# Routed experts: list-driven gather of the chosen rows, scatter of each result row to its pair's place, result rows copied by ScalarE alone

## The chip, the cores and the metric

One Trainium2 chip, one of its cores. The metric is the device time of one execution in microseconds (us). A core has a matrix engine (TensorE, PE in the rows, with its weight loads as PEld), a vector engine (VectorE, DVE), an activation engine (ScalarE, ACT), a general engine (GpSimd, POOL) and a queue engine (SyncE, SP). All of them run on their own and wait for each other by semaphores; 16 DMA engines move data between HBM and the on-chip memories.

## The reference, cut to what matters

The program is three transformer layers on 512 tokens (the last two also on 256 context tokens in part). The change concerns the mixture-of-experts step of the last two layers. There each token picks two of 16 experts, each expert is a small gated network of width 256, and the two results are added with their weights:

```
scores = sigmoid(t @ router_w)
idx    = two experts of the best group            # TOP_K = 2, 16 experts in 4 groups
wts    = scores[idx] / sum(scores[idx])
y      = sum over the 2 chosen e of wts[e] * ((silu(t @ w_gate[e]) * (t @ w_up[e])) @ w_down[e])
y      = y + shared expert(t)
```

A token and one of its two experts are called a pair. The first of these layers has 768 tokens (1,536 pairs), the second 512 (1,024 pairs). On the reference's inputs the routing gives an expert 62 to 129 pairs in the first layer and 36 to 110 in the second (counted by running the reference's formulas).

## The kernel before, in words

The work on an MoE layer is three stages.

**MoeFront** (L2547) routes the tokens, computes the shared expert, and makes the lists. Every expert has one tile of 128 places; a pair's place in its expert's tile is its rank among that expert's pairs, so the pairs of an expert fill its tile from row 0 upwards. Pairs beyond 128 go to overflow tiles, of which there are always 11 in the first layer and 7 in the second, so 27 and 23 tiles are computed whatever the routing. `slot_token` (L2917) holds for each of the places the row of the token; a place that no pair has taken holds 0. GpSimd stores the token rows to `h_rows` in HBM (L2927) and starts the gathers of the first three tiles.

**SparseExperts** (L2938) runs over the tiles t. GpSimd gathers a tile's 128 rows of 4 KB from `h_rows` into one of three buffers (L3166, an indirect DMA driven by a column of `slot_token`). TensorE turns the rows (L3021, `tokens`), multiplies by gate and up weights in three passes (L3037, 24 matmuls, `gate_up`), multiplies the hidden values of the tile before by the down weights (L3059, 12 matmuls, `down`), and turns this tile's hidden values (L3046). The weights of a tile are three 1 MB items, which SyncE loads into a ring of six slots (L3635) as TensorE frees them (`weights_used`). Each item is rounded by ScalarE (L3002) and its rest is formed by VectorE (L3007). ScalarE also rounds the turned tokens (L3082), takes the sigmoid (L3089), and copies the hidden values (L3102). VectorE forms the tokens' rest (L3123), the gated product (L3132, L3134) and the hidden rest (L3146). The 128 x 1024 result rows of a tile lie in two PSUM banks; ScalarE copies the first half (L3096) and VectorE the second (L3142). Then GpSimd stores the tile to `y_rows` (L3176), in tile order, 128 rows always. On GpSimd's queue the gather of tile t+3 stands before the store of tile t-2. Each engine does its instructions in the order that they are written in the loops over t.

An item of an overflow tile is loaded from a place that SyncE reads from a list (`owner_i`); without pairs it is the shared expert's weights, so that the loads are made all the same.

**Combine** (L3191) gathers each token's two result rows from `y_rows` by `pair_slot` (L3216, 12 indirect DMAs in the first layer, 8 in the second), after the last store has landed. ScalarE weighs the first row (L3224), VectorE adds the second (L3231), TensorE turns the sums (L3256) and VectorE adds them to the residual (L3244).

## Time and profile before

| | us |
|---|---|
| median of 3 runs | 2980.38 |
| lowest and highest of the 3 | 2979.22, 4762.29 |
| the profiled execution | 2992.32 |
| its span on the core | 2990.5 |

The rows further down come from the profiled execution; times in them count from the start of its span. A row of a timeline has the start, the duration, the engine, the line, the operation with output and input, a count, and in brackets how long the engine had been idle and what ended that. A windows row has the busy time of each engine in a stretch, the granted TensorE clock (1.00 is 2.4 GHz), the mean busy share of the 16 DMA engines and what they moved. "Released by" is inferred from semaphores.

### The profile page before, as it was taken

Reading aid. Unit: us, or ns where it says so; the run is one execution under the profiler, and the core shown is the slowest. Engines: PE = TensorE matmul, PEld = TensorE weight load, DVE = VectorE, ACT = ScalarE, POOL = GpSimd, SP = SyncE. Lnnn points to the kernel's source line nnn. Section 1 sums busy time; section 2 is a strip of 40 time slices with the busy share of each in tenths; the row PEclk is TensorE's granted clock in tenths of the full one; section 3 lists DMA queues with packets and bytes.
Section 4 is the critical chain, followed back from the end, with each engine's and each line's share of the span. In section 5 each row is a group of like instructions: output and inputs, shape, how many; then the busy total and the mean of one; then the engine's idle time right before and its main releaser. Section 6 shows DMA issues by size and latency. Waiting matters only on the chain.

```text
span 2990.5 us, 55539 instructions
## 1 busy us (share of the span) xinstructions
PE 2587.5 (87%) x23248; PEld 2003.5 (67%) x23248; DVE 1742.7 (58%) x2676; ACT 1190.3 (40%) x1728; POOL 407.4 (14%) x447
## 2 busy tenths in 40 slices
PE   6979889999986889988888888889995879988995
PEld 5745467878764556865777757677775646766774
DVE  3655545444443554436677773489985265547996
ACT  2423333222232146233222222457764247545774
POOL 1010000000011020002434310212211030011221
PEclk9978979999998789996999989899997989989998
DMA  4247812222210000100000031189984200026996
GB/s 168 85 161 277 328 57 97 86 84 85 103 67 32 6 1 1 71 22 2 4 4 4 4 128 62 46 314 417 402 335 185 80 1 2 15 76 262 412 415 247
DMA packets 63819, 385.05 MB, mean 129 GB/s; under 512 B 7840, under 2 KB 7856, under 8 KB 27232
## 3 DMA queue, kind: packets, MB, share of 16 engines
q1 hardware_dynamic: 41792, 292.60, 25.5%
q0 software_dynamic: 21792, 89.08, 7.7%
q8 instruction: 177, 2.90, 0.4%
q14 instruction: 58, 0.48, 0.0%
HBM read 344.91 MB, written 36.70 MB: 128 GB/s over the span
## 4 chain that ended last, share of the span: by engine, by line
PE 72%; DVE 10%; DVEq 5%; ACT 3%; issue 3%; DMA 3%; POOL 1%; PEld 1%; PEldq 1%; ACTq 1%; POOLq 0%; SPq 0%
PE psum L427 14%; PE psum L631 12%; PE psum L3037 9%; PE psum L2121 4%; PE psum L1171 4%; PE psum L3059 4%; PE psum L1190 3%; PE psum L1181 2%; PE psum L1811 2%; PE psum L2683 2%; PE psum L1717 2%; PE psum L409 2%; DMA weight_slots<-in_weights 2%; DVEq L2302 1%; PE psum L1029 1%
## 5 line engine op out<-in xcount | busy, mean ns | idle before, releaser
L427 PE MATMUL psum<-arena_r 128*128 128x512 f32 (+1 forms) x976 | 312.4, 361 | 4.3 <-DVE weight_slots_r L453 4.2
L631 PE MATMUL psum<-arena_r 128*128 128x512 f32 x704 | 250.8, 397 | 10.8 <-issue 3.9
L427 PE MATMUL psum<-arena_r,weight_slots_r 128*128 128x512 f32 (+1 forms) x696 | 249.0, 358 | 0.0
L448 ACT ACTIVATE arena_r<-weight_slots 128x1024 fp32r<-128x1024 f32 x73 | 76.5, 1058 | 335.3 <-PE psum L427 251.0
L2121 PE MATMUL psum<-x_t 64*64 64x64 f32 x5376 | 181.8, 221 | 31.9 <-DVEq L2302 15.0
L631 PE MATMUL psum<-arena_r,weight_slots_r 128*128 128x512 f32 x528 | 209.1, 396 | 0.0
L427 PEld LDWEIGHTS psum<-arena_r 128*128 128x128 f32 x976 | 179.2, 190 | 35.7 <-issue 4.3
L2121 PEld LDWEIGHTS psum<-x_t 64*64 64x64 f32 x5376 | 167.7, 135 | 43.8 <-DVEq L2302 19.8
L427 PE MATMUL psum<-h_t_r,arena_r 128*128 128x512 f32 (+1 forms) x528 | 192.3, 364 | 0.0
L3007 DVE TENSOR_TENSOR weight_slots_r<-weight_slots,arena_r 128x2048 fp32r<-128x2048 f32 x78 | 177.8, 2287 | 12.3 <-ACT arena_r L3002 11.8
L3007 DVE TENSOR_TENSOR weight_slots_r<-weight_slots,h_t_r 128x2048 fp32r<-128x2048 f32 x72 | 164.1, 2286 | 15.1 <-ACT h_t_r L3002 14.7
L631 PEld LDWEIGHTS psum<-arena_r 128*128 128x128 f32 x704 | 133.8, 190 | 45.6 <-issue 13.5
L3002 ACT ACTIVATE arena_r<-weight_slots 128x2048 fp32r<-128x2048 f32 x78 | 149.0, 1915 | 36.9 <-DMA weight_slots<-in_weights 36.6
L1255 DVE TENSOR_REDUCE stat<-psum 128x1 f32<-128x768 f32 (+1 forms) x112 | 98.8, 882 | 108.9 <-PE psum L1171 108.7
L3037 PE MATMUL psum<-weight_slots_r,arena_r 128*128 128x512 f32 x400 | 158.6, 397 | 0.0
L3002 ACT ACTIVATE h_t_r<-weight_slots 128x2048 fp32r<-128x2048 f32 x72 | 137.8, 1917 | 36.3 <-DMA weight_slots<-in_weights 36.0
L3037 PE MATMUL psum<-arena_r 128*128 128x512 f32 x416 | 134.3, 404 | 15.7 <-issue 15.2
L427 PEld LDWEIGHTS psum<-arena_r,weight_slots_r 128*128 128x128 f32 x696 | 131.7, 189 | 20.5
L631 PE MATMUL psum<-h_t_r,arena_r 128*128 128x512 f32 x352 | 140.4, 399 | 0.0
L3037 PE MATMUL psum<-h_t_r,arena_r 128*128 128x512 f32 x384 | 122.5, 400 | 9.1 <-issue 9.0
L1171 PE MATMUL psum<-arena 64*128 64x384 f32 (+2 forms) x416 | 122.0, 535 | 8.6 <-POOL arena L1221 4.9
L2231 ACT ACTIVATE x_t<-psum 128x256 f32<-128x256 f32 x120 | 46.1, 384 | 185.2 <-PE psum L2121 184.1
(456 smaller groups left out, 5531.3 us busy)
## 6 DMA issues: line engine op xcount, KB each, us to landing
weight_slots<-in_weights SPq DMA_DIRECT2D x277, 1024.0 KB, 7.1
y_rows<-arena POOLq DMA_DIRECT2D x50, 512.0 KB, 7.8
h_rows<-arena POOLq DMA_DIRECT2D x10, 512.0 KB, 2.9
x_keep<-x_t POOLq DMA_DIRECT2D x1, 3072.0 KB, 9.0
x_t<-x_keep POOLq DMA_DIRECT2D x1, 3072.0 KB, 14.8
x_t<-in_x POOLq DMA_DIRECT2D x1, 2048.0 KB, 9.8
out_x<-x_t SPq DMA_DIRECT2D x1, 2048.0 KB, 7.2
arena<-in_toe POOLq DMA_DIRECT2D x1, 1792.0 KB, 7.1
```

Source lines behind the costliest of these rows:

```text
L409: last = self.nc.tensor.matmul(self.bank(n), w[:, kt, :], self.operand(part, kt, a, b), start=(kt == order[0] and i == 0), stop=(kt == ord ...
L427: last = self.nc.tensor.matmul(self.bank(n), w[:, kt, :], self.operand(part, kt, a, b), start=(i == 0), stop=(i == len(passes) - 1))
L448: self.nc.scalar.activation(self.w_hi[:, t % 2], self.tile_weights(self.kern.slots, t), ACT.Copy).then_inc(self.rounded[0], 1)
L631: last = nc.tensor.matmul(bank, w(p, k), x(q, k), start=(k == j == 0), stop=(k == n - 1 and j == 2))
L1171: last = t_.matmul(s[:, r, a:b], q, key[:, a:b], start=True, stop=True)
L1190: last = t_.matmul(self.out_bank()[64 * e:64 * e + 64, :], self.units[u][2](i), self.probs_t[:, u % 4, i * P:(i + 1) * P], start=(i == 0), ...
L1255: v.reduce_max(kern.row_max[:, par], self.score_bank(u), mybir.AxisListType.XY)
L2121: last = t.matmul(self.by_token(out, c - 2 * g, e, d), self.by_token(lhs, c, e, d), self.by_token(rhs, c, e, d), start=start, stop=stop)
L3002: self.nc.scalar.activation(self.weights(item)[0], x, ACT.Copy).then_inc(self.rounded[0], 1)
L3007: self.nc.vector.tensor_tensor(out=self.kern.slots_r[:, slot, :], in0=self.kern.slots[:, slot, :], in1=hi.bitcast(F32), op=ALU.subtract).t ...
L3037: last = nc.tensor.matmul(ps[t % 2], x[:, t % 2, kt * P:(kt + 1) * P], w[:, k, :], start=(kt == 0 and i == 0), stop=(kt == KT - 1 and i == 2))
L3059: last = nc.tensor.matmul(ps[5 + half], x[:, t % 2, k * P:(k + 1) * P], w[:, k, half * 512:(half + 1) * 512], start=(k == 0 and i == 0), s ...
```

## The change

The lists now hold pair numbers. The number of a pair is 128 j + p for the j-th group of 128 and row p; a place that no pair has taken gets a number out of range. `slot_token` is formed from it by subtracting the token count for the second half of the pairs. The indirect DMAs carry a bound, and a row whose number is beyond it is neither read nor written. The result rows of a tile are written to the places of their pairs in `y_rows` by an indirect DMA (instead of a plain one), so Combine reads `y_rows` in order with plain DMAs. Three token buffers are cleared once ahead of the first gather, since rows that are not gathered keep what was there. Both halves of the result rows are copied by ScalarE. The constants of the lists and the size of `y_rows` follow; PE's work is the same.

```diff
         dve.wait_ge(self.listed[0], self.listed[1] + 1)
-        v.tensor_copy(m.slot_token, ps[4][:, 0:m.tiles])
+        listed = ps[4][:, 0:m.tiles]
+        second, pair, token = self.gt[:, 0:m.tiles], self.gt[:, 32:32 + m.tiles], self.gt[:, 64:64 + m.tiles]
+        v.tensor_scalar(second, listed, float(n * P - NO_ROW), float(n * P), ALU.is_ge, ALU.mult)
+        v.tensor_scalar(pair, listed, float(NO_ROW), None, ALU.add)
+        dve.drain()
+        v.tensor_tensor(out=token, in0=pair, in1=second, op=ALU.subtract)
+        v.tensor_copy(m.slot_pair, pair)
+        dve.drain()
+        v.tensor_copy(m.slot_token, token)
         dve.drain().then_inc(self.slots_known[0], 1)
...
         pool.wait_ge(self.gu[0], self.gu[1] + 2 * len(self.segs))
+        for t in range(3):
+            self.nc.gpsimd.memset(self.experts.tok[:, t, :], 0.0)
+        pool.drain()
         for t in range(3):
             self.experts.gather(pool, t)
...
-        def rows_out(t):
-            act.wait_ge(self.down[0], self.down[1] + 2 * t + 1)
+        def rows_out(t, half):
+            act.wait_ge(self.down[0], self.down[1] + 2 * t + 1 + half)
...
-            nc.scalar.activation(self.y[:, t % 2, 0:512], ps[5], ACT.Copy).then_inc(self.y_act[0], 1)
+            nc.scalar.activation(self.y[:, t % 2, half * 512:(half + 1) * 512], ps[5 + half], ACT.Copy).then_inc(
+                self.rows_out[half][0], 1)
...
             if t >= 1:
-                rows_out(t - 1)
+                rows_out(t - 1, 0)
             hidden(t)
+            if t >= 1:
+                rows_out(t - 1, 1)
             if t + 1 < T:
                 self.round_item(act, self.dn_item[t])
...
-        def rows_out(t):
-            dve.wait_ge(self.down[0], self.down[1] + 2 * t + 2)
...
-            nc.vector.tensor_copy(self.y[:, t % 2, 512:1024], ps[6]).then_inc(self.y_dve[0], 1)
...
-                                bass.IndirectOffsetOnAxis(ap=self.m.slot_token[:, t:t + 1], axis=0)).then_inc(
-                                    self.landed[t % 3][0], 16)
+                                bass.IndirectOffsetOnAxis(ap=self.m.slot_token[:, t:t + 1], axis=0),
+                                bounds_check=self.m.n * P - 1, oob_is_err=False).then_inc(self.landed[t % 3][0], 16)
...
-            pool.dma_start(A["y_rows"][t * P:(t + 1) * P, :], self.y[:, t % 2, :]).then_inc(self.stored[t % 2][0], 16)
+            pool.indirect_dma_start(A["y_rows"], bass.IndirectOffsetOnAxis(ap=self.m.slot_pair[:, t:t + 1], axis=0),
+                                    self.y[:, t % 2, :], None, bounds_check=2 * self.m.n * P - 1,
+                                    oob_is_err=False).then_inc(self.stored[t % 2][0], 16)
...
-                pool.indirect_dma_start(self.rows[:, j, i, :], None, self.kern.A["y_rows"],
-                                        bass.IndirectOffsetOnAxis(ap=self.m.pair_slot[:, j * self.n + i:j * self.n + i + 1],
-                                                                  axis=0)).then_inc(self.landed[i][0], 16)
+                row = (j * self.n + i) * P
+                pool.dma_start(self.rows[:, j, i, :], self.kern.A["y_rows"][row:row + P, :]).then_inc(self.landed[i][0], 16)
```

On ScalarE one tile in the middle of the first MoE layer reads as follows before (`weight_slots` are the ring's slots, `arena` and `h_t` the on-chip work areas):

```order
L3002 ACTIVATE h_t_r<-weight_slots 128x2048 x2
L3089 ACTIVATE arena<-psum 128x256
L3082 ACTIVATE arena_r<-psum 128x1024
L3002 ACTIVATE arena_r<-weight_slots 128x2048
L3096 ACTIVATE arena<-psum 128x512
L3102 ACTIVATE arena_r<-psum 128x256
```

and now, with the same work under new line numbers (the weights are rounded on L3017):

```order
L3017 ACTIVATE h_t_r<-weight_slots 128x2048 x2
L3104 ACTIVATE arena<-psum 128x256
L3097 ACTIVATE arena_r<-psum 128x1024
L3017 ACTIVATE arena_r<-weight_slots 128x2048
L3111 ACTIVATE arena<-psum 128x512
L3118 ACTIVATE arena_r<-psum 128x256
L3111 ACTIVATE arena<-psum 128x512
```

The second copy of 128 x 512 stands behind the copy of the hidden values and ahead of the two roundings that open the next tile. VectorE loses its copy L3142 between the second weight rest and the hidden rest, and keeps the order of the others.

On GpSimd the first MoE layer has, before, from the stores of the token rows to the loop over tiles:

```order
L2927 DMA h_rows<-arena 128x1024 x6
L3166 DMA arena<-h_rows,arena 128x1024 x6
L3176 DMA y_rows<-arena 128x1024
L3166 DMA arena<-h_rows,arena 128x1024
L3176 DMA y_rows<-arena 128x1024
```

and now:

```order
L2939 DMA h_rows<-arena 128x1024 x6
L2947 MEMSET arena 128x1024 x3
L3175 DMA arena<-h_rows,arena 128x1024 x6
L3185 DMA y_rows<-arena 1536x1024
L3175 DMA arena<-h_rows,arena 128x1024
L3185 DMA y_rows<-arena 1536x1024
```

The three clears stand between the wait for the lists and the first gathers. The stores keep their places between the gathers, and their target is now the whole of `y_rows`.

## Rows read from the trace of the kernel before

**Rows 1.** Page, parts 1 and 2: busy time by engine; DMA share in 40 slices.
```profile
PE 2587.5 (87%) x23248; PEld 2003.5 (67%) x23248; DVE 1742.7 (58%) x2676; ACT 1190.3 (40%) x1728; POOL 407.4 (14%) x447
...
DMA  4247812222210000100000031189984200026996
```

**Rows 2.** Windows: stretch, length, PE, PEld, DVE, ACT, POOL busy, PE clock, DMA share, GB/s.
```profile
2000.00:2050.00 50.00, 48.09 (x229) 38.33 (x227) 47.92 (x42) 38.64 (x36) 11.92 (x11) 1.00 1.01 419
```

**Rows 3.** DMA view of 2000 to 2100 us: all packets, then GpSimd's queue.
```profile
DMA packets 7158, 41.79 MB, mean 418 GB/s; under 512 B 800, under 2 KB 800, under 8 KB 3321
...
q0 software_dynamic: 2840, 10.33, 25.4%
```

**Rows 4.** PE timeline: first gate_up matmuls of some tiles, in both MoE layers.
```profile
1991.39 0.70 PE L3037 MATMUL psum<-arena_r 128*128 128x512 f32 x2
...
2092.94 0.47 PE L3037 MATMUL psum<-arena_r 128*128 128x512 f32 x1 [0.75 <-issue]
...
2135.01 0.47 PE L3037 MATMUL psum<-arena_r 128*128 128x512 f32 x1 [0.74 <-issue]
...
2144.50 0.47 PE L3037 MATMUL psum<-h_t_r,arena_r 128*128 128x512 f32 x1
...
2227.14 0.47 PE L3037 MATMUL psum<-h_t_r,arena_r 128*128 128x512 f32 x1
...
2749.10 0.47 PE L3037 MATMUL psum<-arena_r 128*128 128x512 f32 x1
...
2851.33 0.47 PE L3037 MATMUL psum<-arena_r 128*128 128x512 f32 x1 [0.70 <-issue]
...
2941.28 0.47 PE L3037 MATMUL psum<-h_t_r,arena_r 128*128 128x512 f32 x1
```

**Rows 5.** Groups by line and shape, 1960 to 2240 us: count, busy us, mean ns, idle before.
```profile
L3007 DVE TENSOR_TENSOR weight_slots_r<-weight_slots,arena_r 128x2048 fp32r<-128x2048 f32 x40 | 91.2, 2287 | 7.6 <-ACT arena_r L3002 7.3
...
L3002 ACT ACTIVATE arena_r<-weight_slots 128x2048 fp32r<-128x2048 f32 x40 | 76.5, 1916 | 21.5 <-DMA weight_slots<-in_weights 21.2
...
L3142 DVE COPY arena<-psum 128x512 f32<-128x512 f32 x26 | 17.8, 684 | 0.1
L3096 ACT ACTIVATE arena<-psum 128x512 f32<-128x512 f32 x27 | 15.8, 586 | 3.2 <-PE psum L3059 3.2
L3176 POOL DMA_DIRECT2D y_rows<-arena x26 | 14.8, 569 | 141.3 <-DVE arena L3142 141.3
...
```

**Rows 6.** Tile view of h_rows: GpSimd's duration per gather, min/median/max ns.
```profile
L3166 POOL DMA_INDIRECT arena<-h_rows,arena x50: 942/1644/3027, 1940.9 to 2908.1; - x50
```

**Rows 7.** Timelines of Combine: first gather, first and last weighing, last adds; both layers.
```profile
2244.61 0.99 POOL L3216 DMA_INDIRECT arena<-y_rows,arena  x1 [2.62 <-DMA y_rows<-arena]
...
2251.31 1.15 ACT L3224 ACTIVATE arena<-arena 128x1024 f32<-128x1024 f32 x1 [11.89 <-DMA arena<-y_rows,arena]
...
2265.89 1.15 ACT L3224 ACTIVATE arena<-arena 128x1024 f32<-128x1024 f32 x1 [2.57 <-DMA arena<-y_rows,arena]
...
2268.28 6.35 DVE L3244 SCALAR_TENSOR_TENSOR x_t<-psum,mod_all,x_t 128x256 f32<-128x256 f32 x16
...
2958.76 0.99 POOL L3216 DMA_INDIRECT arena<-y_rows,arena  x1 [2.85 <-DMA y_rows<-arena]
...
2976.33 6.35 DVE L3244 SCALAR_TENSOR_TENSOR x_t<-psum,mod_all,x_t 128x256 f32<-128x256 f32 x16
```

**Rows 8.** DMA view of 1880 to 1915 us: plain transfers alone on the DMA engines.
```profile
h_rows<-arena POOLq DMA_DIRECT2D x6, 512.0 KB, 2.9
```

**Rows 9.** GpSimd's timeline: two stores of token rows back to back.
```profile
1888.64 1.23 POOL L2927 DMA_DIRECT2D h_rows<-arena  x2 [8.50 <-ACT arena L2751]
```

**Rows 10.** A clear by GpSimd; second MoE layer: first gather, first turn of gathered rows.
```profile
L2005 POOL MEMSET h_t<- 128x3072 f32 x1 | 2.7, 2680 | 0.0
...
2703.88 1.01 POOL L3166 DMA_INDIRECT arena<-h_rows,arena  x1 [27.94 <-DVEq L2918]
...
2715.53 1.08 PE psum L3021 x8
```

More of the change, by code:

```diff
@@ L2526, in __init__ @@
         self.slot_token = self.take(k, self.tiles).bitcast(U32)
+        self.slot_pair = self.take(k, self.tiles).bitcast(U32)
         self.pair_slot = self.take(k, 2 * n).bitcast(U32)
@@ L2537, in __init__ @@
         self.thresholds, self.jump0, self.first_slot = view["thresholds"], view["jump0"], view["first_slot"]
-        self.tile_slot, self.overflow_no, self.token = view["tile_slot"], view["overflow_no"], view[f"token_{n}"]
+        self.tile_slot, self.overflow_no, self.pair = view["tile_slot"], view["overflow_no"], view[f"pair_{n}"]
         self.row_bufs = k.part(18432, 2, D)
@@ L2901, in vector @@
            spread(self.tile, "j s", "j s", [2 * n, m.tiles], s=1), ALU.is_equal)
-        tt(self.tile_token, self.tile_token, spread(m.token, "j s", "j s", [2 * n, m.tiles], s=1), ALU.mult)
+        tt(self.tile_token, self.tile_token, spread(m.pair, "j s", "j s", [2 * n, m.tiles], s=1), ALU.mult)
         dve.drain().then_inc(self.matched[0], 1)
@@ L2975, in __init__ @@
         self.down = self.count("rows_down", 2 * T)
-        self.y_act, self.y_dve = self.count("rows_out_act", T), self.count("rows_out_dve", T)
+        self.rows_out = [self.count(f"rows_out_{half}", T) for half in (0, 1)]
         self.stored = [self.count(f"rows_out_stored_{i}", 16 * len(range(i, T, 2))) for i in (0, 1)]
@@ L3053, in down @@
             pe.wait_ge(self.hid[0], self.hid[1] + t + 1)
-            for half, copied in ((0, self.y_act), (1, self.y_dve)):
+            for half, copied in enumerate(self.rows_out):
                 if t >= 1:
@@ L3135, in hidden @@
                                     op=ALU.mult).then_inc(self.made[0], 1)
-        def rows_out(t):
-            dve.wait_ge(self.down[0], self.down[1] + 2 * t + 2)
-            if t >= 2:
-                s, base = self.stored[t % 2]
-                dve.wait_ge(s, base + 16 * (t // 2))
-            nc.vector.tensor_copy(self.y[:, t % 2, 512:1024], ps[6]).then_inc(self.y_dve[0], 1)
         def hidden_rest(t):
@@ L3155, in vector @@
                 self.rest_item(dve, self.gu_item[t + 1] + 1)
-            if t >= 1:
-                rows_out(t - 1)
             hidden_rest(t)
@@ L3160, in vector @@
                 self.rest_item(dve, self.dn_item[t])
-        rows_out(T - 1)
     def gather(self, pool, t):
@@ L3173, in store @@
         def store(t):
-            pool.wait_ge(self.y_act[0], self.y_act[1] + t + 1)
-            pool.wait_ge(self.y_dve[0], self.y_dve[1] + t + 1)
-            pool.dma_start(A["y_rows"][t * P:(t + 1) * P, :], self.y[:, t % 2, :]).then_inc(self.stored[t % 2][0], 16)
+            for copied in self.rows_out:
+                pool.wait_ge(copied[0], copied[1] + t + 1)
+            pool.indirect_dma_start(A["y_rows"], bass.IndirectOffsetOnAxis(ap=self.m.slot_pair[:, t:t + 1], axis=0),
+                                    self.y[:, t % 2, :], None, bounds_check=2 * self.m.n * P - 1,
+                                    oob_is_err=False).then_inc(self.stored[t % 2][0], 16)
         for t in range(T):
@@ L3767, in moe_consts @@
              row(np.tril(np.ones((N_EXP, N_EXP)), -1)), row(P * np.arange(1, 6)), row(N_EXP - 1 - e), row(P * e),
-             row(P * np.arange(27)), row(np.arange(11)), p + P * (np.arange(12)[None, :] % 6), p + P * (np.arange(8)[None, :] % 4)]
+             row(P * np.arange(27)), row(np.arange(11)), p + P * np.arange(12)[None, :] - NO_ROW,
+             p + P * np.arange(8)[None, :] - NO_ROW]
     return np.concatenate([np.asarray(x, np.float32) for x in parts], axis=1)
@@ L3955 @@
     A["h_rows"] = nc.dram_tensor("h_rows", [ALLTOK, D], F32, kind="Internal").ap()
-    A["y_rows"] = nc.dram_tensor("y_rows", [27 * P, D], F32, kind="Internal").ap()
+    A["y_rows"] = nc.dram_tensor("y_rows", [2 * ALLTOK, D], F32, kind="Internal").ap()
     out = nc.dram_tensor("out_x", [P, KT, SEQ], F32, kind="ExternalOutput").ap()
```

6 lines of the change are left out of this document (4 added, 2 removed).

## The prediction

> **What bounds the kernel now.** I read the page first. TensorE is busy for 87% of the span, but the DMA share shows two stretches at 9 tenths and more, about slices 26 to 30 and 36 to 39 [rows 1]. These are the two MoE layers, the only part that the change touches, so the question is what sets their pace. The windows view of 50 us from the middle of the first shows everything near its limit at once: TensorE 48.1 us, VectorE 47.9, ScalarE 38.6, DMA share 1.01 at 419 GB/s, full clock [rows 2]. An expert tile takes about 10 us there, so these are some 9.6, 9.6 and 7.7 us of work per tile.
>
> Which of them is first? The DMA view gives 41.79 MB in 100 us [rows 3]. A tile moves three weight items of 1 MiB (3.15 MB), 128 gathered rows and 128 stored rows of 4 KB (0.52 MB each): 4.19 MB, or 10.03 us at 418 GB/s. The first matmuls of gate_up give the pace in fact. In the first layer tiles 3 to 13 start at 1991.39 and 2092.94, 10.16 us per tile; tiles 13 to 26 run to 2227.14, 10.32 us. In the second layer tiles 3, 13 and 22 start at 2749.10, 2851.33 and 2941.28, which gives 10.22 and 9.99 us. The shortest step shown is 2135.01 to 2144.50, 9.49 us: so long is a tile when TensorE waits for nothing [rows 4]. So the DMA engines are first, at 10.03, with VectorE and TensorE some 0.5 us behind. Every gain in the tile loop lies between 10.2 and 9.5, whatever is taken off.
>
> **VectorE's copy goes to ScalarE.** VectorE loses 0.68 us per tile and comes to 8.9; ScalarE gains 0.59 and comes to 8.3 [rows 2, 5]. While the DMA engines set 10.03, that alone is worth nothing. It counts once they are relieved: VectorE's 9.6 then no longer stands in the way of 9.5. On ScalarE the new copy stands ahead of the two roundings that open the next tile (1.92 us each), and behind them VectorE waits for the rounded weights. The cover is ScalarE's idle time, of which 21.5 us stands before half of its roundings in 27 tiles, ended by weights that landed [rows 5]. I take 9.6 for a tile that is relieved of the DMA limit, 0.1 above the shortest step.
>
> **Rows left out, tiles without pairs.** The first layer has 16 expert tiles and 11 overflow tiles. No expert has more than 129 pairs, so one overflow tile gets a row and ten get none; in the second layer all seven are empty. Their rows are neither gathered nor stored, only the weights are loaded: 3.15 MB, 7.5 us at 418 GB/s, well below 9.6. Gathers run three tiles ahead and stores two behind, so the relief comes gradually from the step of tile 13 on. From there I take 9.6. First layer: 13 steps, 134.2 us now and 124.8 then, 9.4 gained. Second layer: 9 steps, 89.95 now and 86.4 then, 3.55 gained. Together 13.0 us [rows 4].
>
> **Rows left out, tiles with pairs.** Here a tile has 96 chosen rows in the mean of the first layer and 64 in the second, and the trace shows no transfer with rows left out. One end is that time goes with bytes: 3.93 and 3.67 MB, 9.4 and 8.8 us, so that 9.6 to 9.65 is reached; 10 steps of 101.55 and 102.23 us become 96.5 each, 10.8 gained. The other end is that nothing goes: the chosen rows of a tile are its lowest rows, since a pair's place is its rank, and an expert with 36 pairs or more has the lowest quarter of its tile full. A weight item has landed only when the last of 16 DMA engines has done its part. If an engine always serves the same few rows, the engines of the low rows carry as much as today and the pace stays at their 10.03. The row nearest to a full set of low rows is the present pace, so I take this end: 10.05 per step, the 0.1 to 0.17 above it being jitter that VectorE's new slack takes up. That is 1.05 and 1.7 us, 2.8 together [rows 3, 4].
>
> The Trainium skill ("DMA: Bandwidth & Descriptors", section "The descriptor swizzle") says which engine writes which partitions in a 128-partition transfer: groups of four, the lower 64 partitions all on the first eight engines. By it 64 chosen rows would leave eight engines as full as before and eight with weights alone, which speaks against this part of the change; the sum would be the one with 2.8. No row here shows it for a list-driven transfer.
>
> **Stores by list.** GpSimd prepares two list-driven transfers per tile. One takes 1.64 us in the median, 3.03 at most, against 0.57 for a plain store [rows 5, 6]. Two make 3.3 us, at worst 6.1, in a tile of 9.6: hidden. A store is released by ScalarE's second copy and has two tiles' time until its buffer is used again. The last store of a layer lies open: 0.4 us more to prepare, against a tile without rows that has nothing to move. I take zero, with 1 us to either side per layer.
>
> **Combine reads in order.** Now, in the first layer, the first gather starts at 2244.61, the first pair of rows is weighed at 2251.31, the last at 2265.89, and the last adds end at 2268.28 + 6.35: 30.0 us. In the second it is 2958.76 to 2976.33 + 6.35, 23.9 us [rows 7]. A plain 0.52 MB transfer alone lands in 2.9 us, of which 1.25 are bytes at 418 GB/s, so 1.65 is fixed; two are issued in 1.23 us, faster than they are moved [rows 8, 9]. The first pair (1.05 MB, 2.5 us) then lands 4.2 us after the first issue, the others 2.5 us apart, the sixth at 16.8. Behind it are the weighing (1.15), the joining (1.28 in the same kind of step, an estimate from the weighing's 1.15 and its 1,024 columns) and 16 adds (6.35). VectorE does the first two pairs' adds (3.2) between joining 4, which ends at 14.1, and joining 5: that makes 17.3, two joinings to 19.9, 16 adds to 26.2. With four pairs: 14.1 + 6.35 = 20.5. So 3.8 and 3.4 us go, 7.2 together. If reading in order is no faster than by list, the gain is nothing; more than this can hardly go, since VectorE is then busy almost throughout.
>
> **What is added ahead of the first tile.** Three clears of 1,024 columns: 3,072 columns took 2.68 us. In the second layer the first gather starts at 2703.88 and its rows are first turned at 2715.53, 11.7 us later [rows 10]; TensorE is on the shared expert until then, and that is the cover. So zero; without it 2.7 us per layer. VectorE gets four more operations on 27 columns ahead of its first adds, from zero to 0.3 us each (a copy of 512 columns takes 0.68 [rows 5]); most fall into its wait for TensorE. I take 0.25 us per layer, 0.5 in all.
>
> **Sum.** 13.0 + 2.8 + 7.2 - 0.5 = 22.5 us less. The profiled execution takes 2992.3 us, 1.8 more than its span, and would take 2969.8. The median of the runs shown is 2980.4, 11.9 below the profiled one; I take the same difference from it: 2957.9, and forecast 2958.
>
> **Rivals.**
> 1. *Bytes decide, on all engines alike.* Then the tiles with pairs give 10.8 instead of 2.8: 30.5 less, 2950. For it: the DMA limit is seen as a rate over all engines. Against it: chosen rows crowd at the low end.
> 2. *A row left out costs as much as one moved,* so that the change does not relieve the transfers. All steps stay near 10.05 to 10.1: 2.8 in the tiles with pairs, 2.9 in the first layer's last 13 steps, nothing in the second's, 7.2 in Combine: 12.4 less, 2968. For it: the pace per packet is all that the trace shows. Against it: nothing has to cross to HBM.
> 3. *ScalarE becomes the bound.* Its 8.3 us stand in a queue behind weights that may land late, and VectorE's rests and TensorE wait behind it. With 10.0 in the last steps, 4.2 goes in the first layer there and nothing in the second: 13.7 less, 2967. For it: the idle 21.5 us before its roundings [rows 5]. Against it: 1.3 us of slack per tile at 9.6.
> 4. *GpSimd becomes the bound: slower.* If a transfer with a list and a bound takes it more than 4.8 us, two exceed 9.6 and GpSimd sets the step. At 6 us each the 42 steps counted above (428 us) become 504, 76 more, with 7 gained in Combine: 3049. From about 5.8 us each it is 2% slower. Against it: 3.03 us is the longest seen [rows 6].
>
> **How the numbers follow.** Forecast 0.42; rival 1 0.28; rivals 2 and 3 0.1 each; rival 4 0.06; more than 38 us less 0.04. The forecast's own range is 2951 to 2964 (1 us per layer at the last stores, Combine less by half). With rival 1 and its lower bound (9.5 everywhere, some 8 us more) it reaches down to 2942, with rivals 2 and 3 and half of Combine up to 2977. Over 2% is about 60 us, about what a measurement of this kernel can tell from no change. Faster by that would need steps below 9.5: 0.02. Slower by that is rival 4 beyond 5.8 us: 0.04. Within 2%: 0.94.
>
> **What would show it.** Right: steps of 9.5 to 9.7 from tile 13 on and of about 10.05 before; packets of GpSimd's queue down by more than half; last weighing some 17 us after Combine's first issue. Wrong: steps below 9.8 in tiles 3 to 13 (rival 1); above 9.9 in the last tiles with DMA share 1.0 (rival 2) or with ScalarE never idle (rival 3); list-driven transfers over 4 us on GpSimd (rival 4).

## The result and the profile after

The changed kernel takes 2969.28 us in the median of 10 runs, the kernel before 2980.37 beside it: a ratio of 0.9966 [0.9954, 0.9978], 11.1 us faster. The forecast was 2958, 22.5 us less; its range of 2942 to 2977 holds the result, but only half of the gain is there. In a second measurement, beside other runs of before, the ratio was 0.9947 [0.9929, 0.9965], 16.0 us faster. The run of 4762.29 us of the kernel before is a slow one, and the ratios leave such runs out.

The page of the changed kernel, parts 1 to 3, of which the lines answer to [rows 1]:

```profile
PE 2571.6 (87%) x23248; PEld 1999.5 (67%) x23248; DVE 1716.5 (58%) x2634; ACT 1211.1 (41%) x1778; POOL 419.7 (14%) x453
...
DMA  4247812222221000100000031179964200016995
...
DMA packets 63820, 353.63 MB, mean 119 GB/s; under 512 B 15520, under 2 KB 15536, under 8 KB 27232
...
q0 software_dynamic: 21792, 57.65, 5.2%
```

and the same two DMA lines of the kernel before:

```profile
DMA packets 63819, 385.05 MB, mean 129 GB/s; under 512 B 7840, under 2 KB 7856, under 8 KB 27232
...
q0 software_dynamic: 21792, 89.08, 7.7%
```

The rows without a pair are indeed not moved: 31.4 MB are gone, all from GpSimd's queue. But that queue has as many packets as before, and 7,680 more of them are small. That is the number of rows left out: 50 tiles of 128 rows, less 2,560 pairs, in the gather and again in the store. A row that the bound skips is still a packet.

The pace of the tiles, as in [rows 4]: first matmuls of gate_up of tiles 3, 13, 26 of the first MoE layer and 0, 3, 13, 22 of the second (PE's timeline after):

```profile
1977.28 0.47 PE L3052 MATMUL psum<-arena_r 128*128 128x512 f32 x1
...
2079.33 0.47 PE L3052 MATMUL psum<-arena_r 128*128 128x512 f32 x1
...
2204.52 0.48 PE L3052 MATMUL psum<-h_t_r,arena_r 128*128 128x512 f32 x1
...
2695.83 0.77 PE L3052 MATMUL psum<-arena_r 128*128 128x512 f32 x1 [2.60 <-issue]
...
2728.30 0.47 PE L3052 MATMUL psum<-arena_r 128*128 128x512 f32 x1
...
2831.92 0.47 PE L3052 MATMUL psum<-arena_r 128*128 128x512 f32 x1 [0.74 <-issue]
...
2919.85 0.47 PE L3052 MATMUL psum<-h_t_r,arena_r 128*128 128x512 f32 x1
```

The tiles without pairs (13 to 26, 13 to 22) now take 9.63 and 9.77 us each. Those with pairs (3 to 13) take 10.21 and 10.36, no less than before. The windows view of these four stretches (columns as in [rows 2]) says what the DMA engines did there:

```profile
1977.30:2079.30 102.00, 97.47 (x460) 77.58 (x460) 90.16 (x71) 82.46 (x81) 28.66 (x20) 1.00 0.98 383
2088.90:2204.50 115.60, 115.19 (x554) 93.40 (x553) 108.05 (x84) 97.12 (x96) 22.91 (x21) 1.00 0.90 343
2728.30:2831.90 103.60, 97.59 (x461) 77.49 (x461) 90.45 (x71) 82.41 (x81) 29.98 (x20) 1.00 0.94 358
2841.00:2920.00 79.00, 77.78 (x373) 62.65 (x372) 72.81 (x58) 65.69 (x66) 16.26 (x13) 1.00 0.89 336
```

The tiles with pairs of the kernel before, first and second layer, read

```profile
1991.40:2092.90 101.50, 97.50 (x460) 77.64 (x460) 95.20 (x81) 78.32 (x72) 25.41 (x20) 1.00 1.01 416
2749.10:2851.30 102.20, 97.08 (x460) 77.47 (x460) 95.22 (x81) 77.78 (x72) 26.09 (x20) 1.00 1.01 413
```

In the second and fourth line of after TensorE is busy almost throughout; the DMA engines have room. In the first and third the engines are not full either, in the mean: 0.98 and 0.94, at 383 and 358 GB/s instead of 416 and 413. Yet TensorE idles 4 to 6 us, and the tiles gain nothing. A mean of 16 engines below 1 with a pace that does not move is what crowding on some of them would look like.

The start of the second layer, as in [rows 10]. GpSimd's timeline after:

```profile
2676.26 2.74 POOL L2947 MEMSET arena<- 128x1024 f32 x3 [27.95 <-DVEq L2930]
2680.21 2.33 POOL L3175 DMA_INDIRECT arena<-h_rows,arena  x1 [1.21 <-issue]
2682.84 1.03 POOL L3175 DMA_INDIRECT arena<-h_rows,arena  x1 [0.30 <-issue]
2684.18 2.47 POOL L3175 DMA_INDIRECT arena<-h_rows,arena  x1 [0.30 <-issue]
```

and the chain of waits there:

```profile
2681.05 10.01 POOLq L135
...
2691.30 1.94 PE psum L3036 x8
```

TensorE's first turn of gathered rows stands in the waits view (us in total, times, longest) as

```profile
PE psum L3036 <- POOLq L135: 4.3, 1, 4.3
```

It waits 4.3 us for GpSimd. Line 135 is where an engine reports the end of its stage. Before, the same wait was 0.9 us and was ended by VectorE. The last transfer that GpSimd issues ahead of that report is the third gather, and the DMA view of its issue gives its landing 6.7 us later, at 2690.9, 0.4 ahead of the turn:

```profile
arena<-h_rows,arena POOLq DMA_INDIRECT x1, 6.7
```

The first tile's own rows landed 5.5 us after 2680.21 by the same view, so it was not for these.

Combine, as in [rows 7]: first issue, first and last weighing, last adds in the first layer, then first issue and last adds in the second (timelines after):

```profile
2221.39 6.36 POOL L3228 DMA_DIRECT2D arena<-y_rows  x12 [1.41 <-DMA y_rows<-arena]
2226.43 1.15 ACT L3234 ACTIVATE arena<-arena 128x1024 f32<-128x1024 f32 x1 [8.26 <-DMA arena<-y_rows]
...
2239.77 1.15 ACT L3234 ACTIVATE arena<-arena 128x1024 f32<-128x1024 f32 x1 [1.32 <-DMA arena<-y_rows]
...
2242.72 6.35 DVE L3254 SCALAR_TENSOR_TENSOR x_t<-psum,mod_all,x_t 128x256 f32<-128x256 f32 x16
...
2936.71 4.27 POOL L3228 DMA_DIRECT2D arena<-y_rows  x8 [1.42 <-DMA y_rows<-arena]
...
2952.54 6.35 DVE L3254 SCALAR_TENSOR_TENSOR x_t<-psum,mod_all,x_t 128x256 f32<-128x256 f32 x16
```

From first issue to the end of the adds it is now 27.7 and 22.2 us, against 30.0 and 23.9: 4.0 us less in both together.

**Where the time went.** The profiled execution of before stands 14.0 us behind that of after when the first MoE layer begins. Of the change only the first layer's lists and clears run ahead of that point, and a second profile of before (below) does not show it: there the layer begins within 4 us of the changed kernel's. So the stages are compared by themselves. Means of two profiles of each kernel, us; a layer's end runs from the last tile's gate_up to the next layer's first matmul or the end of the span:

| stage | before | after | difference | forecast |
|---|---|---|---|---|
| tiles without pairs, 13 + 9 steps | 134.5 + 90.5 | 126.0 + 87.2 | -11.9 | -13.0 |
| tiles with pairs, 10 + 10 steps | 101.7 + 102.1 | 102.2 + 103.9 | +2.3 | -2.8 |
| ends with Combine | 48.7 + 49.4 | 45.5 + 46.8 | -5.8 | -7.2 |
| second layer, front and first 3 steps | 4.6 + 29.9 | 8.2 + 31.2 | +4.9 | +0.5 |
| sum | | | -10.5 | -22.5 |

The sum agrees with the 11.1 us of the first measurement; the second gave 16.0. The 12 us that are missing are 5.1 in the tiles with pairs, 4.4 at the second layer's start, 1.4 in the ends and 1.1 in the tiles without pairs. (Of the 5.8 us in the ends Combine has 4.0; 1.2 more lies in the last tiles, ahead of its first issue.)

### The profile page after: what moved, and what is told of

Same layout as the page of the kernel before. It is cut to its first block, busy times and chain, and to the rows that moved or that the text cites. A ratio compares the mean times of both kernels' runs of the same rounds, so it can differ in the third digit from the quotient of the medians.

```text
span 2966.7 us, 55659 instructions
## 1 busy us (share of the span) xinstructions
PE 2571.6 (87%) x23248; PEld 1999.5 (67%) x23248; DVE 1716.5 (58%) x2634; ACT 1211.1 (41%) x1778; POOL 419.7 (14%) x453
## 3 DMA queue, kind: packets, MB, share of 16 engines
q0 software_dynamic: 21792, 57.65, 5.2%
## 4 chain that ended last, share of the span: by engine, by line
PE 71%; DVE 10%; DVEq 5%; ACT 4%; issue 3%; DMA 3%; POOL 1%; PEld 1%; PEldq 1%; POOLq 1%; ACTq 1%; SPq 0%
PE psum L427 15%; PE psum L631 13%; PE psum L3052 9%; PE psum L2121 4%; PE psum L1171 4%; PE psum L3074 4%; PE psum L1190 3%; PE psum L1181 2%; PE psum L1811 2%; PE psum L2687 2%; PE psum L409 2%; PE psum L1717 2%; DMA weight_slots<-in_weights 2%; DVEq L2302 1%; PE psum L1029 1%
## 5 line engine op out<-in xcount | busy, mean ns | idle before, releaser
L631 PE MATMUL psum<-arena_r 128*128 128x512 f32 x704 | 250.8, 397 | 10.9 <-issue 4.0
L2121 PE MATMUL psum<-x_t 64*64 64x64 f32 x5376 | 180.8, 220 | 32.3 <-DVEq L2302 15.2
L631 PEld LDWEIGHTS psum<-arena_r 128*128 128x128 f32 x704 | 133.8, 190 | 45.5 <-issue 13.6
L3017 ACT ACTIVATE arena_r<-weight_slots 128x2048 fp32r<-128x2048 f32 x78 | 148.5, 1920 | 18.0 <-DMA weight_slots<-in_weights 17.8
L427 PEld LDWEIGHTS psum<-arena_r,weight_slots_r 128*128 128x128 f32 x696 | 131.7, 189 | 20.5
L3017 ACT ACTIVATE h_t_r<-weight_slots 128x2048 fp32r<-128x2048 f32 x72 | 136.9, 1921 | 17.2 <-DMA weight_slots<-in_weights 16.8
```

Of the source, the lines that this page charges most:

```text
L427: last = self.nc.tensor.matmul(self.bank(n), w[:, kt, :], self.operand(part, kt, a, b), start=(i == 0), stop=(i == len(passes) - 1))
L631: last = nc.tensor.matmul(bank, w(p, k), x(q, k), start=(k == j == 0), stop=(k == n - 1 and j == 2))
L2121: last = t.matmul(self.by_token(out, c - 2 * g, e, d), self.by_token(lhs, c, e, d), self.by_token(rhs, c, e, d), start=start, stop=stop)
L3017: self.nc.scalar.activation(self.weights(item)[0], x, ACT.Copy).then_inc(self.rounded[0], 1)
```

## The experiments

Two theories stood after the first profile. **Crowding**: the chosen rows of a tile are its lowest, a few DMA engines serve them all, and a weight item lands with the slowest engine. Its rival: the packets of the rows left out cost what was saved, wherever the rows stand. **Clears**: the wait at the second layer's start comes from the clears and from what stands between them and the end of GpSimd's stage. Its rivals: first rows that land late, or chance. The table has what all kernels showed, us (front: from the last matmul of the layer's fore part to the first gate_up; the steps as above); the text takes them one by one.

| kernel | ratio to before | tiles 3-13, layers 1, 2 | 13-26, 13-22 | front, layer 2 |
|---|---|---|---|---|
| before, two profiles | | 101.6, 102.2; 101.9, 101.9 | 134.2, 90.0; 134.8, 91.1 | 4.60; 4.60 |
| after, two profiles | 0.9966; 0.9947 | 102.1, 103.6; 102.4, 104.2 | 125.2, 87.9; 126.8, 86.4 | 8.84; 7.60 |
| spread | 0.9912 | 99.8, 97.4 | 125.0, 86.7 | 6.25 |
| spread8 | 0.9933 | 103.1, 100.3 | 127.5, 87.7 | 11.06 |
| noclear | 0.9918 | 102.8, 103.3 | 126.5, 90.2 | 4.60 |
| dvecopy | 0.9942 | 100.8, 101.7 | 126.9, 87.9 | 7.29 |
| actcopy_alone | 0.9983 | 102.6, 102.4 | 131.7, 92.2 | 4.60 |
| gather_all | 0.9982 | 100.7, 100.2 | 130.6, 92.3 | 8.51 |
| spread_earlyclear | 0.9925 | 98.6, 97.9 | 126.0, 87.4 | 4.60 |
| onegather | 0.9942 | 102.2, 103.4 | 125.2, 87.7 | 4.60 |
| spread_onegather | 0.9924 | 99.0, 97.9 | 124.8, 86.7 | 4.60 |

Spread, spread8, noclear and dvecopy were measured together, as were after again, spread_earlyclear, actcopy_alone and gather_all, and the last two with the second profile of before.

**before_again**: how far a stage repeats.

> The kernel before, unchanged, for a second profile: how far the lengths of its stages repeat. Theory: the stages of the MoE layers repeat within 2 us (first layer's steps of tiles 3 to 13 and 13 to 26 at 101.5 and 132 to 134, second layer's 102.2 and 90 to 92, front of the second layer 4.6, Combine stages the same), and the 14 us that lay ahead of the first MoE layer in the first profile do not repeat: the layer's first gate_up stands some 10 us or more before 1961.6. Rival: the first profile is typical and the changed kernel is 14 us ahead before its MoE layers begin.

The first gate_up stands at 1944.10 instead of 1961.56, so the 14 us ahead of the first MoE layer were that one execution's. Within the layers the stages repeat to 1.2 us. Over all kernels that should not differ there, the ten steps of a stretch scatter by 1 to 2 us, and once the nine steps by nearly 4 (90.2 in noclear beside 86.4 to 87.9): a difference of 5 is one, a difference of 1 is none.

**spread**: the rank of a pair in its expert gets a row so that sixteen pairs in turn fall on sixteen groups of four rows; all else as in the changed kernel.

```diff
+LANES = (np.arange(P) % 4 + 4 * (np.arange(P) // 32 % 2)) * 16 + 8 * (np.arange(P) // 64) + np.arange(P) // 4 % 8
...
-    parts = [p < q, np.ones((P, P)), row(np.arange(P)), row(np.tril(np.ones((4, 4)), -1)),
+    parts = [p < q, np.ones((P, P)), row(LANES), row(np.tril(np.ones((4, 4)), -1)),
```

> The changed kernel with one constant changed: the pairs of an expert fill its tile not from row 0 upwards but in an order that takes one row from each of 16 groups in turn (groups of four neighbouring rows and the four rows 32 further on, lower 64 rows first). Theory 1, crowding: the 16 DMA engines each serve a fixed such group, so the low rows kept eight of them as full as before; now the load goes with the rows, the steps of tiles 3 to 13 fall from 10.2 and 10.36 us to 9.6 to 9.8 in both layers, 8 to 14 us less than the changed kernel, about 2957 us. Theory 2, ScalarE's queue holds the step: steps and time stay within 2 us of the changed kernel. Theory 3, a row left out costs a packet whatever its place: the same, no change.

**spread8**: the same place in the code, but neighbouring ranks 8 rows apart, sixteen in a round, so that a tile is filled evenly from end to end.

```diff
+LANES = np.arange(P) % 8 * 16 + np.arange(P) // 8
```

> The changed kernel with the same constant changed in another way: consecutive pairs go 8 rows apart, so that each block of eight neighbouring rows gets one pair in 16. If an engine serves eight neighbouring rows, this spreads the load and the steps of tiles 3 to 13 fall to 9.6 to 9.8, and the other order of this call crowds. If it serves groups of four and the four rows 32 further on, 64 pairs lie on every second engine, as full as before, so steps stay at 10.1 to 10.4 and the time within 3 us of the changed kernel. Theories 2 and 3: no change with either order.

Spread has a ratio of 0.9912 [0.9898, 0.9926], spread8 0.9933 [0.9917, 0.9950]. In the second layer, where the tiles have 64 pairs in the mean, the ten steps of spread (first fence, PE's timeline, tiles 3 and 13) and of spread8 (second fence) are

```profile
2724.22 0.47 PE L3052 MATMUL psum<-arena_r 128*128 128x512 f32 x1
...
2821.57 0.48 PE L3052 MATMUL psum<-arena_r 128*128 128x512 f32 x1
```

```profile
2732.43 0.47 PE L3052 MATMUL psum<-arena_r 128*128 128x512 f32 x1
...
2832.72 0.47 PE L3052 MATMUL psum<-arena_r 128*128 128x512 f32 x1 [0.74 <-issue]
```

97.35 and 100.29 us, against 103.6 and 104.2 in the two profiles of the changed kernel. At 9.74 each, spread's tiles with pairs cost hardly more than those without; 9 of these 10 steps lie between 9.45 and 9.74. In the windows view that stretch of spread reads

```profile
2724.20:2821.60 97.40, 96.18 (x461) 77.76 (x461) 89.73 (x70) 80.98 (x81) 23.68 (x20) 1.00 0.97 375
```

About as many bytes go (375 GB/s for 97.4 us, 358 for 103.6) in 6 us less, and TensorE is idle for 1.2 us of it instead of 6. ScalarE's wait for weights that have not landed falls with it. The waits view of the ten steps in the second layer, for the kernel before, the changed kernel and spread in turn (one line for each of two work areas; us in total, times, longest), has

```profile
ACT arena_r L3002 <- DMA weight_slots<-in_weights: 9.4, 9, 1.6
ACT h_t_r L3002 <- DMA weight_slots<-in_weights: 9.0, 7, 1.9
```

```profile
ACT arena_r L3017 <- DMA weight_slots<-in_weights: 8.3, 8, 1.5
ACT h_t_r L3017 <- DMA weight_slots<-in_weights: 7.3, 10, 1.3
```

```profile
ACT h_t_r L3017 <- DMA weight_slots<-in_weights: 1.9, 3, 1.4
ACT arena_r L3017 <- DMA weight_slots<-in_weights: 0.3, 1, 0.3
```

18.4, 15.6 and 2.2 us. The traces also hold, for each weight item, the sixteen times at which the DMA engines reported their parts. In these ten steps the last report comes 3.2 us behind the first before the change (median of some 30 items, in both profiles), 4.5 and 4.9 us in the changed kernel, and 2.3 to 2.8 in the three kernels with spread's rows. So the engines are further apart in the changed kernel than before, and closer together where the rows are dealt out.

Which rows hold the pairs decides; the packets of the rows left out are the same in number in the changed kernel, spread and spread8, so they are not what held the tiles back. (Whether the engine is what is full, or the part of the on-chip memory that holds its rows, these runs do not tell apart.) Two more kernels with spread's rows (below) give 97.9 and 97.9. The first layer, with 96 pairs in the mean and so less to spread, goes from 102.1 and 102.4 to 99.8, 98.6 and 99.0: less than the 9.6 to 9.8 per step that were expected in both layers.

The Trainium skill ("DMA: Bandwidth & Descriptors", section "The descriptor swizzle") has each of the sixteen engines write eight given partitions, two runs of four that lie 32 apart. By that map the changed kernel has engines with all eight rows in every tile of 36 pairs or more, spread gives each engine one row in sixteen, and spread8 uses every second engine first, so that it loads its fullest less than the changed kernel only in tiles of up to 52 pairs. The trace agrees for these list-driven transfers: by the inputs, of the second layer's tiles 3 to 12 five have 36 to 48 pairs, and spread8 takes back about half of spread's gain there (100.3, between 103.9 and 97.4); of the first layer's none has under 62, and spread8 gains nothing (103.1).

**noclear**: the three clears and their drain left out, so that rows without a pair hold what was there.

```diff
-        for t in range(3):
-            self.nc.gpsimd.memset(self.experts.tok[:, t, :], 0.0)
-        pool.drain()
```

> The changed kernel without the three clears and the drain behind them ahead of the first gathers; rows that are not gathered keep what the stage before left. Theory 1, the clears delay GpSimd's end of the stage, for which TensorE waits: in the second MoE layer the first turn comes 3 to 4 us earlier, TensorE's clock does not fall as far, and the first two steps lose their extra 2.6 us, so 4 to 7 us less in all, about 2964 us; the first MoE layer is unchanged, since the shared expert still runs there. Rival: list-driven transfers with a bound are themselves slow to prepare, so that the start stays late and less than 2 us goes.

Ratio 0.9918 [0.9905, 0.9931]. The front of the second layer is 4.60 us again, as before the change, and the first three steps take 29.7. Without the clears the wait is gone. That does not say yet how 4 us of work under a cover of 11.7 comes to light.

**onegather**: the clears as they are, but only the first of the three early gathers ahead of the end of GpSimd's stage.

```diff
-        for t in range(3):
-            self.experts.gather(pool, t)
+        self.experts.gather(pool, 0)
...
+        for t in (1, 2):
+            self.gather(pool, t)
         for t in range(T):
```

> The changed kernel with all three clears where they are, but only the first tile's gather ahead of the end of GpSimd's stage; the second and third go behind it. Theory (TensorE waits for GpSimd's end of stage, which lasts until the last gather ahead of it has landed): the front of the second layer falls from 7.6 to 8.8 us to 4.6 to 5.3, as if there were no clears; about 3 us faster than the changed kernel, ratio 0.992 to 0.995. Rival (TensorE waits for the clears and for the first tile's own rows): the front stays above 7 us and nothing is gained.

The waits view and GpSimd's timeline of onegather at that place:

```profile
PE psum L3035 <- DVEq L135: 0.9, 1, 0.9
```

```profile
2671.15 2.74 POOL L2947 MEMSET arena<- 128x1024 f32 x3 [27.93 <-DVEq L2930]
2675.10 2.32 POOL L3174 DMA_INDIRECT arena<-h_rows,arena  x1 [1.21 <-issue]
2683.58 1.04 POOL L3174 DMA_INDIRECT arena<-h_rows,arena  x1 [6.17 <-DVEq L135]
```

TensorE waits 0.9 us, for VectorE as before the change, and the front is 4.60, with all three clears in place. So neither the clears nor the first tile's rows are what TensorE waits for, but the end of GpSimd's stage, and this lasts until the last gather ahead of it has landed. The clears matter by making that gather late. The ratio is 0.9942 [0.9929, 0.9956]; against the changed kernel's two, the 3 to 4 us of the stage can't be told from the runs' scatter, only from the stage itself.

**dvecopy** puts the second copy back on VectorE (the lines of the change that move it, undone); **actcopy_alone** moves the copy in the kernel before and leaves out the rest of the change.

> The changed kernel with the second half of the result rows copied by VectorE again, at its old place. Theory 1, the DMA engines set the steps with pairs: those stay at 10.1 to 10.4; in the tiles without pairs VectorE's 9.6 us of work are back, so their steps go from 9.64 and 9.77 to 9.7 to 9.9, 0 to 4 us more than the changed kernel. Theory 2, ScalarE's queue sets the steps with pairs: they fall to 10.0 or less and the time falls by 3 us or more.

> The kernel before with the second half of each result row copied by ScalarE, and nothing else of the change. Theory: worth nothing within 3 us either way (ratio 0.999 to 1.001), as the changed kernel with the copy back on VectorE differed little. Rival (VectorE's turn bounds the steps, so the copy carries part of the gain): steps of the tiles with pairs fall from 10.2 to 9.9, 5 us or more faster, ratio under 0.998.

Dvecopy has 0.9942 [0.9925, 0.9959], just below the changed kernel's two ratios, and the same pace in the tiles without pairs to 2 us; its steps with pairs, 100.8 and 101.7, lie 1.3 to 2.5 us below the changed kernel's, at the edge of the scatter. Actcopy_alone has 0.9983 [0.9966, 1.0000], and its steps with pairs are at 102.6 and 102.4 as before. The copy is worth nothing that these runs can tell from zero, by itself or in company.

**gather_all**: every place is gathered, one without a pair reading the last row; the store still leaves rows out.

```diff
-        v.tensor_copy(m.slot_token, token)
+        v.tensor_scalar(m.slot_token, token, float(n * P - 1), None, ALU.min)
```

> The changed kernel, but a place without a pair reads the last row (every row is gathered); the scatter still skips. Theory (the bytes of gather and store count alike): the tiles without pairs go halfway back, first layer's thirteen steps from 125.2 to about 129.5 us, second's nine from 87.9 to 89, so 4 to 6 us slower than the changed kernel. Rival 1 (the gather's skipped bytes carry all): thirteen steps back at 134 and nine at 90, 11 us slower. Rival 2 (the stores carry all): no slower.

The tiles 13 and 26 of its first layer (PE's timeline):

```profile
2081.32 0.47 PE L3052 MATMUL psum<-arena_r 128*128 128x512 f32 x1 [0.69 <-issue]
...
2211.91 0.48 PE L3052 MATMUL psum<-h_t_r,arena_r 128*128 128x512 f32 x1
```

130.6 us, halfway back, as bytes that count alike in gather and store would have it. The second layer's nine steps are at 92.3, all the way back, as rival 1 has it, and so is the time, 11 us slower in the median than the changed kernel measured with it (ratios 0.9982 [0.9963, 1.0001] and 0.9947): no rival is settled by this run. What it adds is a surprise: the tiles with pairs are faster when all rows are gathered (100.7 and 100.2 us) than when the lowest alone are (means 102.2 and 103.9). In the second layer the 100.2 lies below all five profiles with every chosen row at the low end (101.7 to 104.2), in the first the 100.7 is level with the lowest of them (100.8 to 102.8). That fits no count of bytes, and a pace set by the fullest engine alone would make them equal. What goes with it is the spread of the engines' reports: 3.2 us in the second layer with all rows gathered, 4.5 and 4.9 with the lowest alone; ScalarE waits 8.9 us for weights there, not 15.6. Why leaving rows of the gather out costs time there stays open.

**spread_earlyclear** has spread's rows, and the clears moved ahead of the wait for the lists; **spread_onegather** has spread's rows and onegather's edit.

```diff
-        pool.wait_ge(self.slots_known[0], self.slots_known[1] + 1)
         pool.wait_ge(self.gu[0], self.gu[1] + 2 * len(self.segs))
         for t in range(3):
             self.nc.gpsimd.memset(self.experts.tok[:, t, :], 0.0)
         pool.drain()
+        pool.wait_ge(self.slots_known[0], self.slots_known[1] + 1)
```

> Consecutive pairs on all sixteen engines, and the three clears moved ahead of the wait for the lists, into time in which GpSimd waits (27.95 us at the second layer). Theory: both losses go: second layer front 4.6 us and first three steps 29.8 (as without clears), steps with pairs 97.4 us for ten (as with the spread rows), so 4 us under the spread version: ratio 0.988 to 0.991. Rival (the second layer's loss at its start is a matter of when the gathers land beside the weights, not of the clears): front 6 to 7 us and first steps 32, ratio 0.991 to 0.993.

> The same with the pairs spread over all engines. Theory: the two gains add: front 4.6 to 5.3, ten steps of tiles 3 to 13 at 98 to 100 in the first layer and 97.4 in the second; ratio 0.988 to 0.991, level with the version that spreads and clears early (2952.9 beside 2977.5). Rival (the spread version's first profiles were lucky): second layer's ten steps above 100, ratio above 0.993.

> The changed kernel once more, beside the others of this group. In the profiles so far the change gains 9.0 us in the first MoE layer's thirteen tiles without pairs, 2.0 in the second's nine, 2.3 and 1.7 in the Combines, and loses 6.8 us at the second layer's start (front 4.60 to 8.84, first three steps 29.90 to 32.47), 0.5 and 1.4 in the tiles with pairs; that sums to 6.3 us, where the medians gave 11.1. Theory: the ratio lies in 0.995 to 0.998 again, and the second layer's start shows a wait of TensorE for GpSimd of 2 to 7 us again. Rival: the first measurement was off, and beside the same runs of before it stands with the version without clears at 0.992.

The changed kernel once more (after_again) has a ratio of 0.9947, just below the 0.995 to 0.998 expected, and the wait of TensorE for GpSimd is there again, 3.6 us; the rival's 0.992 is outside its interval.

Spread_earlyclear takes 2952.88 us in the median beside 2961.49 of the changed kernel (after_again) and 2977.52 of before; spread_onegather 2952.21 beside 2979.34 of before. Both fronts are 4.60, and both keep spread's steps, so the two gains add in the stages. The ratios, 0.9925 [0.9902, 0.9947] and 0.9924 [0.9902, 0.9945], lie above the 0.988 to 0.991 that was expected: each has one run that is 8 us or more above its others. These two have the lowest medians, but spread alone, at 2956.95 beside 2984.28 and a ratio of 0.9912, can't be told from them: that the gains add is seen in the stages, not in the time.

Spread_earlyclear's rival was half right: its first three steps take 32.6 us in the second layer, although TensorE does not wait there, and 32.3 in the first.

## Why the prediction came out half right

**Tiles without pairs: right.** 9.6 was forecast; 9.63 and 9.75 were found in the first layer, 9.77 and 9.60 in the second, with TensorE busy almost throughout. The copy had no part in it that can be seen: "VectorE's 9.6 then no longer stands in the way" is not borne out, as dvecopy, with the copy on VectorE, takes 9.76 in both layers. One sign that was named did not come: the packets of GpSimd's queue are not down by more than half but as many as before, and its bytes are down by 35%. Rival 2 falls all the same, although its 2968 is next to the measured time: its mechanism would have kept these tiles near 10.05. That the stated range holds the result is luck: its upper end was drawn from rivals 2 and 3, and the forecast's own range ended at 2964.

**Tiles with pairs: the crowding was right, the step behind it failed.** "The chosen rows of a tile are its lowest rows" and "an engine always serves the same few rows" were put as one end and taken; spread shows that the place of the rows holds these tiles back, and that rival 1, bytes on all engines alike, comes near where the rows are spread (97.4 for ten steps in the second layer, forecast at 96.5). But the step "10.05 per step, the 0.1 to 0.17 above it being jitter that VectorE's new slack takes up" failed. The steps stayed at 10.2 and 10.4, so that 2.3 us were lost instead of 2.8 gained. VectorE's slack took up nothing: it turned into waiting for ScalarE, on which the second copy now stands ahead of the roundings, so that the cover named for it, ScalarE's idle time, did not cover it. In the ten steps of the first and second layer VectorE waits 5.3 and 6.0 us for the rounded weights before, 10.9 and 12.3 in the changed kernel, 4.4 and 5.5 in dvecopy and 10.5 and 11.0 in actcopy_alone (waits view); the copies taken off VectorE were 6.8 us in ten steps. Why the second layer's steps got slower than before, by 1.8 us, is open, as with gather_all.

**The clears: the cover was wrong.** "TensorE is on the shared expert until then, and that is the cover" named 11.7 us from the first gather to the first turn. TensorE was indeed busy, but the first turn also waits for the end of GpSimd's stage, and three gathers stood ahead of that. In the kernel before the third was issued at 2706.48 and, by the DMA view, landed 5.7 us later, at 2712.2, so 3.3 us ahead of the turn: that was the cover. The clears and their drain put the first gather 3.95 us later, the preparing of it takes 2.33 instead of 1.01 (it now falls beside work of VectorE, see the last section), so the third comes 1.4 us later still, and lands after 6.7 instead of 5.7. That is 6.3 us against a cover of 3.3, and TensorE's wait grew by 3.4. Of the 4.9 us lost in the stage, the front has 3.6 in the mean of two profiles. The first layer loses nothing there (front 4.33 in every profile of both): its third gather landed 7.2 us ahead of the first turn before and still 2.9 ahead of it after.

The other 1.3 us is the first three steps, 32.5 in one profile of the changed kernel and 30.0 in the other. What differs is the granted clock. In the 10 us from the first gate_up and the 10 after (windows of the changed kernel, then of the same kernel's second profile):

```profile
2695.80:2705.80 10.00, 9.41 (x33) 7.46 (x34) 3.13 (x3) 1.39 (x3) 0.00 (x0) 0.71 0.30 88
2705.80:2715.80 10.00, 8.58 (x35) 6.88 (x36) 8.67 (x6) 6.45 (x6) 0.99 (x1) 0.83 0.52 213
```

```profile
2693.50:2703.50 10.00, 8.71 (x34) 6.79 (x34) 3.75 (x4) 2.42 (x4) 0.92 (x1) 0.83 0.46 167
2703.50:2713.50 10.00, 9.28 (x44) 7.58 (x45) 9.35 (x8) 7.92 (x7) 1.05 (x2) 1.00 0.68 264
```

0.71 and 0.83, against 0.83 and 1.00: the engine, which had idled 4.3 and 3.6 us, stays on the lower of its two levels (1.2 of 2.4 GHz) for longer in the one. In 13 profiles the slow start is there in 6 second layers and one first layer, three of these seven without any longer wait ahead (actcopy_alone, and spread_earlyclear in both layers). So it needs no longer wait; but it is there in 4 of the 6 starts with one and in 3 of the 20 without. Whether these 1.3 us belong to the change stays open.

**Combine: the right mechanism, its start undersized.** The first pair of rows was to land 4.2 us after the first issue and the sixth at 16.8. They were weighed at 5.0 and 18.4; behind the second pair the distances are 2.5 us as forecast, at 416 GB/s, and from the last weighing to the end of the adds it is 9.3 us against 9.4. These 1.6 us, missing in each layer, arise in the first two pairs: the first is 0.8 late, and the second is weighed 3.4 us behind it instead of 2.5. The first transfer of the twelve landed after 3.7 us, where 2.9 had been read from transfers alone [rows 8], and in the 5 us from 2222 the engines moved 295 GB/s, behind that 416. So the terms "1.65 is fixed" and, for the second pair, "2.5 us apart" were too small at the start of a row of transfers; why it starts slowly is not shown. Combine gives 4.0 of the 7.2 us.

**Stores by list and the copy: right at zero.** GpSimd's list-driven transfers take 1.08 us in the median for a gather and 1.11 for a store, never over 3.0 in two profiles, so that rival 4 falls. ScalarE with the second copy idles before its roundings still, and the last tiles are at 9.6 to 9.8, so rival 3 falls; dvecopy agrees.

## What to carry to other kernels

Rows left out by a bound freed bytes here, not packets, and in tiles that kept some rows they helped only as far as these were dealt evenly over the DMA engines: decide the places of the chosen rows, not only their number. What covers an added step is not the time until its data are used but until the next wait that stands behind it on the engine, an end-of-stage report above all; move the work that need not stand ahead of it. And before a difference of two profiles is explained, compare a second profile of the same kernel, stage by stage: here 14 us of it were one execution's.

## What was not expected of the hardware

- A row beyond the bound of a list-driven transfer stays a packet of under 512 bytes: 21,792 packets on GpSimd's queue with and without the bound, 31.4 MB fewer.
- GpSimd's end of stage was reported 0.1 to 0.4 us behind the landing of its last gather in both layers of all 13 profiles, and where TensorE waited for it the turn came within 0.5 us of the landing (the changed kernel, spread, spread8, dvecopy, gather_all): landing 2690.9 and first turn 2691.3 in the changed kernel; with spread8 the third gather took 8.9 us to land (2697.5), and the turn came at 2697.9.
- A gather right behind the clears took GpSimd 2.2 to 2.7 us in the second layer, but 1.09 in the first, so it is not the clears. What goes with it is VectorE's forming of a weight rest. In the changed kernel the first gather (2680.21 to 2682.54) and the third (2684.18 to 2686.65) started while these ran on VectorE:

```profile
2679.30 2.28 DVE L3022 TENSOR_TENSOR weight_slots_r<-weight_slots,arena_r 128x2048 fp32r<-128x2048 f32 x1
...
2683.50 2.28 DVE L3022 TENSOR_TENSOR weight_slots_r<-weight_slots,arena_r 128x2048 fp32r<-128x2048 f32 x1
```

  In the 13 profiles 314 of 1,210 list-driven transfers took GpSimd over 1.5 us. 312 of them started beside such a rest, and all of these ended 0.84 to 0.96 us behind its end.
- Steps of a tile that waits for nothing alternate between 9.48 and 9.73 us (spread, tiles 13 to 26): the shortest step of [rows 4], 9.49, is one half of a pair, and 9.6 the pace.
